# Attention of a decoder step: groups of two query heads of each of two kv heads, on halves of TensorE's array

### Which function is being tuned?

```python
def _gqa_sink_attend(q, k, v, mask, sinks):
    s = jnp.einsum('...qkgd,...skd->...kgqs', q, k, preferred_element_type=jnp.float32) * (HEAD_DIM ** -0.5)
    s = jnp.where(mask, s, -jnp.inf)
    sink = sinks.astype(jnp.float32).reshape(N_KV_HEADS, GROUP)[:, :, None, None]
    m = jnp.maximum(jnp.max(s, axis=-1, keepdims=True), sink)
    p = jnp.exp(s - m)
    p = p / (jnp.sum(p, axis=-1, keepdims=True) + jnp.exp(sink - m))
    return jnp.einsum('...kgqs,...skd->...qkgd', p.astype(v.dtype), v)

def _swa_prompt(q, k, v, sinks):      # blocks of 128 queries see their own and the previous 128 keys
    ...
    o = _gqa_sink_attend(qb, kk, vv, mask[None, :, None, None], sinks)
    return o.reshape(B, L, Q_WIDTH)

def _cross_attend(cq, mk, mv):
    B, L = cq.shape[0], cq.shape[1]
    s = jnp.einsum('blhd,bmhd->bhlm', cq, mk, preferred_element_type=jnp.float32) * (MEM_HEAD_DIM ** -0.5)
    p = jax.nn.softmax(s, axis=-1)
    o = jnp.einsum('bhlm,bmhd->blhd', p.astype(mv.dtype), mv)
    return o.reshape(B, L, MEM_WIDTH)
```

### Which lines change?

A group is now 2 query heads of each of the 2 kv heads of a pair. Scores contract over 64 rows: the lower rows give head s=0 into bank 0, the upper rows s=1 into bank 1, in turn. The products with v give 64 columns each: s=0 into partitions 0 to 63 of bank 6 and s=1 into 64 to 127, in turn, 256 query columns at a time. The result then fills 128 partitions x 256 instead of 64 x 512. The zero-padded key copies kodd and mkodd, the zeroing of mkt and of z's upper keys, and their semaphores are gone; sink values are read with a strided view.

```diff
--- before.py
+++ after.py
@@ -105,9 +105,7 @@
         v = at("v", VV, [P, NB + 1, NKV * HD])
         mkv = at("mkv", VV + 5120, [P, 2, 512])
 
-        kodd = at("kodd", OC + 4160, [P, 2, T])
         mkt = at("mkt", VV + 9216, [P, 2, NMEM])
-        mkodd = at("mkodd", ML + 12288, [P, 2, NMEM])
         probs = [at(f"probs{s}", ML + s * 4096, [P, GRP, 2 * P]) for s in range(2)]
         pt = at("pt", ML + 8192, [P, 2, GRP * P])
         stat = at("stat", TAIL + 512, [P, 2, 8, 4])
@@ -234,7 +232,7 @@
         xt_ps, xt_hi, xt_lo = sem("xt_ps"), sem("xt_hi"), sem("xt_lo")
         z_even, z_out = sem("z_even"), sem("z_out")
         v_out, mkv_out, mkt_ps, mkt_out = sem("v_out"), sem("mkv_out"), sem("mkt_ps"), sem("mkt_out")
-        v_ps, pads, kodd_ok = sem("v_ps"), sem("pads"), sem("kodd_ok")
+        v_ps, pads = sem("v_ps"), sem("pads")
         rot_ps, rot_mul, rot_cos, roped = sem("rot_ps"), sem("rot_mul"), sem("rot_cos"), sem("roped")
         row_ps, row_out, rows_sent = sem("row_ps"), sem("row_out"), sem("rows_sent")
         st_ps, st_out, pool_step, pooled_in = sem("st_ps"), sem("st_out"), sem("pool_step"), sem("pooled_in")
@@ -277,7 +275,13 @@
             + [("mem", b, 0) for b in range(NB)]
         NGR = len(groups)
 
-        MEM_ORDER = (0, 2, 1, 3)
+        def four(x):
+
+            return x.rearrange("p (s j) -> p s j", s=2)
+
+        def sinks(x, h):
+            p, j = h // 2, 2 * (h % 2)
+            return x[:, 8 * p:8 * p + 8].rearrange("p (s j) -> p s j", s=2)[:, :, j:j + 2]
 
         def narrow(g):
 
@@ -626,10 +630,7 @@
                         .then_inc(sm_act, 1)
                 if i == 1:
                     ac.wait_ge(mkt_ps, 1)
-                    ac.wait_ge(pads, 5)
-                    for r, dst in ((0, mkt), (64, mkodd)):
-                        ac.activation(dst[r:r + 64, :, :], ps[r:r + 64, 3, :].rearrange("p (t m) -> p t m", t=2),
-                                      ACT.Copy).then_inc(mkt_out, 1)
+                    ac.activation(mkt[:, :, :], ps[:, 3, :].rearrange("p (t m) -> p t m", t=2), ACT.Copy).then_inc(mkt_out, 1)
                 if i < NKT:
                     ac.wait_ge(kt_ps, i + 1)
                     if i:
@@ -683,13 +684,9 @@
                     ac.wait_ge(o_ps, g)
                     ac.activation(pt[:, 0, :], ps[:, 4, :], ACT.Copy).then_inc(pt_act, 1)
                 ac.wait_ge(o_ps, g + 1)
-                if kind == "swa":
-                    r, p = 64 * (h % 2), h // 2
-                    ac.activation(oahi[r:r + 64, 4 * p:4 * p + 4, b * P:b * P + P],
-                                  ps[r:r + 64, 6, :].rearrange("p (j q) -> p j q", j=4), ACT.Copy).then_inc(o_hi, 1)
-                else:
-                    quadrants(ochi[:, :, b * P:b * P + P],
-                              ps[:, 6, :].rearrange("p (a t q) -> p a t q", a=2, t=2)).then_inc(o_hi, 1)
+                out = oahi[:, 2 * h:2 * h + 2] if kind == "swa" else ochi
+                ac.activation(out[:, :, b * P:b * P + P], ps[:, 6, 0:2 * P].rearrange("p (j q) -> p j q", j=2), ACT.Copy)\
+                  .then_inc(o_hi, 1)
                 sample_exps(g - 1)
                 if g in HALF_A:
                     half_split(0, HALF_A.index(g))
@@ -1059,17 +1056,17 @@
                 if g == 2 * NB:
                     pe.wait_ge(roped, 10)
                 if g == NKV * NB:
-                    pe.wait_ge(mkt_out, 2)
-                for j in range(GRP):
-                    if kind == "swa":
-                        p = h // 2
-                        k0, w = (0, P) if b == 0 else ((b - 1) * P, 2 * P)
-                        q = z[:, ZQ + 4 * p + j, b * P:b * P + P]
-                        k = (kodd[:, p, k0:k0 + w] if h % 2 else z[:, ZK + p, k0:k0 + w])
-                    else:
-                        m, w = MEM_ORDER[j], NMEM
-                        q, k = z[:, ZC + m // 2, b * P:b * P + P], (mkodd if m % 2 else mkt)[:, m // 2, :]
-                    last = pe.matmul(ps[:, j // 2, (j % 2) * 256:(j % 2) * 256 + w], q, k, start=True, stop=True)
+                    pe.wait_ge(mkt_out, 1)
+                for j in range(2):
+                    for s in range(2):
+                        rows = slice(64 * s, 64 * s + 64)
+                        if kind == "swa":
+                            k0, w = (0, P) if b == 0 else ((b - 1) * P, 2 * P)
+                            q, k = z[rows, ZQ + 2 * h + j, b * P:b * P + P], z[rows, ZK + h // 2, k0:k0 + w]
+                        else:
+                            w = NMEM
+                            q, k = z[rows, ZC + j, b * P:b * P + P], mkt[rows, j, :]
+                        last = pe.matmul(ps[:, s, 256 * j:256 * j + w], q, k, start=True, stop=True)
                 last.then_inc(sc_ps, 1)
 
             def sample_keys(n):
@@ -1177,8 +1174,6 @@
 
             pe.wait_ge(rot_mul, 9)
             pe.wait_ge(roped, 6)
-            pe.wait_ge(kodd_ok, 1)
-            pe.wait_ge(pads, 4)
             scores(0)
             rotate(9)
             memory(1, 1)
@@ -1210,14 +1205,17 @@
                     pe.wait_ge(row_out, 3)
                 if kind == "swa":
                     for k in range(nk):
-                        last = pe.matmul(ps[:, 6, :], v[:, b - nk + 1 + k, (h // 2) * P:(h // 2) * P + P], pt[:, k, :],
-                                         start=k == 0, stop=k == nk - 1)
+                        for s in range(2):
+                            c = (2 * (h // 2) + s) * HD
+                            last = pe.matmul(ps[64 * s:64 * s + 64, 6, 0:2 * P], v[:, b - nk + 1 + k, c:c + HD],
+                                             pt[:, k, 2 * s * P:2 * s * P + 2 * P], start=k == 0, stop=k == nk - 1)
                 else:
-                    for j, m in enumerate(MEM_ORDER):
+                    for j in range(2):
                         for k in range(2):
-                            last = pe.matmul(ps[:, 6, j * P:j * P + P],
-                                             mkv[:, k, 256 + (m // 2) * P:256 + (m // 2) * P + P],
-                                             pt[:, k, j * P:j * P + P], start=k == 0, stop=k == 1)
+                            for s in range(2):
+                                c = 256 + (2 * j + s) * HD
+                                last = pe.matmul(ps[64 * s:64 * s + 64, 6, j * P:j * P + P], mkv[:, k, c:c + HD],
+                                                 pt[:, k, (2 * s + j) * P:(2 * s + j) * P + P], start=k == 0, stop=k == 1)
                 last.then_inc(o_ps, 1)
                 sample(g)
 
@@ -1498,8 +1496,7 @@
                     split(N_M + 1, 0, PW)
                 if r == 5:
                     ve.wait_ge(roped, 2)
-                    ve.wait_ge(pads, 2)
-                    ve.tensor_copy(kodd[64:P, :, :], z[64:P, ZK:ZK + 2, :]).then_inc(kodd_ok, 1)
+                    ve.wait_ge(pads, 1)
                     ve.tensor_copy(kns[:, :, :], z[:, ZK:ZK + 2, SEQ:T]).then_inc(qs_ok, 1)
 
             for r in range(9):
@@ -1531,10 +1528,10 @@
                 ve.tensor_reduce(st[:, 0, :], probs[s][:, :, 0:w], AX.X, ALU.max).then_inc(sc_max, 1)
                 ve.wait_ge(sc_max, g + 1)
                 if kind == "swa":
-                    ve.scalar_tensor_tensor(st[:, 1, :], st[:, 0, :], -1.0, nsink[:, 4 * h:4 * h + 4], ALU.mult,
+                    ve.scalar_tensor_tensor(four(st[:, 1, :]), four(st[:, 0, :]), -1.0, sinks(nsink, h), ALU.mult,
                                             ALU.min).then_inc(sc_neg, 1)
                     ve.wait_ge(sc_neg, g + 1)
-                    ve.tensor_tensor(st[:, 2, :], st[:, 1, :], prm[:, 4 * h:4 * h + 4], ALU.add).then_inc(sc_snk, 1)
+                    ve.tensor_tensor(four(st[:, 2, :]), four(st[:, 1, :]), sinks(prm, h), ALU.add).then_inc(sc_snk, 1)
                 else:
                     ve.tensor_scalar(st[:, 1, :], st[:, 0, :], -1.0, None, ALU.mult).then_inc(sc_neg, 1)
 
@@ -1553,15 +1550,11 @@
 
                 kind, b, h = groups[g]
                 ve.wait_ge(o_hi, g + 1)
-                if kind == "swa":
-                    r, p = 64 * (h % 2), h // 2
-                    dst = (slice(r, r + 64), slice(4 * p, 4 * p + 4), slice(b * P, b * P + P))
-                    ve.tensor_tensor(oalo[dst], ps[r:r + 64, 6, :].rearrange("p (j q) -> p j q", j=4),
-                                     oahi[dst].bitcast(F32), ALU.subtract).then_inc(o_lo, 1)
-                else:
-                    dst = (slice(0, P), slice(0, 2), slice(b * P, b * P + P))
-                    quadrants(oclo[dst], ps[:, 6, :].rearrange("p (a t q) -> p a t q", a=2, t=2), ochi[dst])\
-                        .then_inc(o_lo, 1)
+                at_j = 2 * h if kind == "swa" else 0
+                dst = (slice(0, P), slice(at_j, at_j + 2), slice(b * P, b * P + P))
+                hi, lo = (oahi, oalo) if kind == "swa" else (ochi, oclo)
```

(14 more changed lines are left out.)

### What did one profiled run look like?

How to read it: one execution, slowest core, us unless ns; L and a number is a source line. 1 busy time by engine, 2 the same in 40 slices (tenths; PEclk the granted TensorE clock), 3 DMA queues, 4 the chain that set the end, 5 groups by cost and what they waited for, 6 DMA issues and landing times.

```text
span 951.6 us, 13707 instructions
## 1 busy us (share of the span) xinstructions
PE 851.1 (89%) x5330; PEld 753.7 (79%) x5330; DVE 544.0 (57%) x627; ACT 437.9 (46%) x553; POOL 162.7 (17%) x137
## 2 busy tenths in 40 slices
PE   4999988889889899999999998489999999999930
PEld 4999986667669899999999776477888888888820
DVE  3122146766653423333332434759999999999917
ACT  3222222655653323323322213357787788778712
POOL 0095024222221000000000044101111111111012
PEclk9999999999989999999999999589999999999975
DMA  7422212810101221222212453799999999999744
GB/s 284 139 89 88 88 54 75 288 45 1 45 1 54 105 105 67 90 105 105 94 55 76 143 173 101 263 386 406 397 402 391 389 403 392 389 403 389 295 92 132
DMA packets 35563, 180.79 MB, mean 190 GB/s; under 512 B 3591, under 2 KB 11431, under 8 KB 19166
## 3 DMA queue, kind: packets, MB, share of 16 engines
q1 hardware_dynamic: 30278, 161.39, 44.1%
q0 software_dynamic: 5248, 18.91, 7.5%
HBM read 166.78 MB, written 17.94 MB: 194 GB/s over the span
## 4 chain that ended last, share of the span: by engine, by line
PE 82%; DVE 8%; ACT 4%; DMA 3%; issue 2%; POOL 0%; SPq 0%; POOLq 0%; ACTq 0%; DVEq 0%
PE ps L1047 8%; PE ps L1048 8%; PE ps L1049 8%; PE ps L1365 6%; PE ps L1367 6%; PE ps L1366 6%; PE ps L886 4%; PE ps L887 4%; PE ps L888 4%; PE ps L1392 3%; PE ps L1393 3%; PE ps L1394 3%; PE ps L1213 3%; ACT probs L596 2%; PE ps L1353 2%
## 5 line engine op out<-in xcount | busy, mean ns | idle before, releaser
L1819 DVE TENSOR_TENSOR elo<-eraw,ehi 128x2048 fp32r<-128x2048 f32 x96 | 218.1, 2291 | 28.5 <-ACT ehi L763 26.6
L763 ACT ACTIVATE ehi<-eraw 128x2048 fp32r<-128x2048 f32 x96 | 183.0, 1916 | 30.3 <-PE ps L1367 18.3
L1460 DVE TENSOR_TENSOR wlo<-raw,whi 128x2432 fp32r<-128x2432 f32 (+1 forms) x25 | 63.4, 2535 | 153.8 <-ACT whi L515 153.8
L1047 PE MATMUL ps<-xhi,whi 128*128 128x260 f32 x384 | 109.5, 285 | 3.5 <-DVE wlo L1634 3.5
L1048 PE MATMUL ps<-xhi,wlo 128*128 128x260 f32 x384 | 109.2, 284 | 0.0
L1049 PE MATMUL ps<-xlo,whi 128*128 128x260 f32 x384 | 109.0, 284 | 0.0
L1365 PE MATMUL ps<-ehi,xethi 128*128 128x512 f32 x256 | 103.3, 404 | 6.3 <-issue 5.0
L1367 PE MATMUL ps<-elo,xethi 128*128 128x512 f32 x256 | 101.3, 396 | 0.0
L1366 PE MATMUL ps<-ehi,xetlo 128*128 128x512 f32 x256 | 101.1, 395 | 0.0
L515 ACT ACTIVATE whi<-raw 128x2432 fp32r<-128x2432 f32 (+1 forms) x25 | 52.3, 2094 | 90.1 <-PE ps L1049 90.1
L1047 PEld LDWEIGHTS ps<-xhi,whi 128*128 128x128 f32 x384 | 73.0, 190 | 3.7 <-DVE wlo L1634 3.7
(11 more groups left out here) (342 smaller groups left out, 1868.8 us busy)
## 6 DMA issues: line engine op xcount, KB each, us to landing
eraw<-w_gate_in SPq DMA_DIRECT2D x32, 1024.0 KB, 21.6
eraw<-w_up_in SPq DMA_DIRECT2D x32, 1024.0 KB, 22.4
eraw<-w_down_in SPq DMA_DIRECT2D x32, 1024.0 KB, 23.8
raw<-wm_in SPq DMA_DIRECT2D x16, 1216.0 KB, 5.3
raw<-wz_in SPq DMA_DIRECT2D x8, 1024.0 KB, 6.0
raw<-wo_in SPq DMA_DIRECT2D x4, 1024.0 KB, 5.1
h_dram<-hall POOLq DMA_DIRECT2D x5, 416.0 KB, 3.6
f_dram<-h_dram SPq DMA_DIRECT2D x1, 2080.0 KB, 21.3
```

What stands on the lines that cost most here:

```text
L763: ac.activation(ehi[s % 3][:, :], eraw[s][:, :], ACT.Copy).then_inc(ehi_ok, 1)
L1047: pe.matmul(out, cols(whi[s], q), mh, start=k == 0, stop=False)
L1819: ve.tensor_tensor(elo[s % 3][:, :], eraw[s][:, :], ehi[s % 3][:, :].bitcast(F32), ALU.subtract)\
```

### How long did it take before?

| what | value |
|---|---|
| median of 3 runs | 948.7 us |
| profiled execution: its own time, its span | 953.48 us, 951.6 us |
| TensorE matmul busy over the span | 851.1 us (89%) |
| VectorE busy | 544.0 us (57%) |
| ScalarE busy | 437.9 us (46%) |
| GpSimd busy | 162.7 us (17%) |
| mean granted TensorE clock | 0.95 |
| chain that ended last, share of TensorE | 82% |

### Faster or slower?

About level: a run takes 0.39% less time than it did.

The changed kernel took 946.53 us (median of 20 runs, 939.70 to 948.79) against 949.07 us for the one before (20 runs, 947.77 to 953.36). The ratio of the two sets of runs is 0.9961, 95% interval 0.9950 to 0.9972: 3.7 us faster by this ratio (2.5 between the two medians), where 16 had been forecast. The profiled runs flatter the change: their spans are 951.6 and 943.3 us, 8.3 apart, since the profiled run of before was among its slowest. Inside a trace only what is clear of that is read here.

What follows compares the result with a forecast made beforehand. TensorE was the nearest thing to a bound in the twenty attention groups; gains of 14, 4 and 1.5 us made 19, less 3 for new waits: 16, so 932.5 us, range 923 to 945.

Steps and rivals of the forecast that it cites:

- Do the halves overlap?: Scores and products with v: if row and column halves both overlap, each group loses about 0.95 + 0.98 us.
- The cost of changing the array's form: TensorE, each group: perhaps 0.3 us lost to changing the array's form four times, an estimate.
- The period at the high clock: Attention groups, product to product: 5.5 to 5.8 us expected, 1.2 us less for each of twelve groups.
- Copy and subtraction: Off TensorE, result copy (0.59 us) and its subtraction (0.69 us) halve their columns: 0.2 and 0.3 us less.
- The sum: Whole kernel: 14 for twelve groups, 4 for memory groups, 1.5 for dropped work, 19; less 3 for new waits, 16 us.
- the four memory groups: Memory groups of the attention, taken as TensorE-bound: 1 us less each, 4 us.
- the zeroing and the copy that go: On the chain: dropped zeroing (0.97 us) and second copy of the memory keys (0.59 us), 1.5 us less.
- new waits: Whole kernel: 3 us taken off the 19 us gain for waits the change may bring.
- the way to a slower kernel: TensorE idles more, a third of groups at low clock, about 5 us more each, halves not overlapping: near 965 us; slower 0.06.

### Why was the prediction wrong: the freed time was paid back at half the clock?

**The main cause.** The change frees TensorE, TensorE then runs more of the attention at 1.2 in place of 2.4 GHz, and this gives most of the gain back. The forecast was 16 us; 3.7 us were measured by the ratio of the runs (0.9961, 0.9950 to 0.9972; medians 949.07 and 946.53 us). The mean granted clock from 150 to 310 us, the stretch of the attention, fell from 0.96 to 0.84, which is from about 13 to about 51 us at the low level. With extra matmuls, whose results nobody uses, in TensorE's waits, the clock of that stretch was 0.95 and the changed kernel took 0.9894 of before; with more of them 0.9858, that is 13.5 us less than before, though one profiled run of that kernel still had 0.90. The same extra matmuls in the kernel before changed nothing (0.9995). And the kernel before with half the score and product columns left out, all on the full array, had 54 us at the low clock and was no faster (1.0008): the low clock comes with the missing work, not with the use of half the array.

In the Trainium skill, the page "TensorE: Matmul & The Clock Gate", Part 1: The HAM clock gate, says that "the default state is throttled, and activity releases the throttle". These runs agree with it in direction: 0.84 without and 0.95 with the extra activity in the changed kernel.

**Do the halves overlap? Right.** It was inferred from one small matmul pair on column halves; for halves of the rows no row of the trace stood behind it, so that part was a guess that came true. Scores went from 1.89 to 1.13 us and products from 1.96 to 1.08 us a group, with as many columns as before, and the score matmuls start in pairs, about 215 ns from pair to pair, where one started every 216 ns. The page "TensorEngine Tiling (Array Packing)" of the Trainium skill, under Key Properties, lets different tiles load and multiply in parallel; the trace agrees with these numbers.

**The cost of changing the array's form: too small.** 0.3 us a group was put down for it, as an estimate. At the high clock the scores took 1.13 in place of 0.95 us, the product 1.08 in place of 0.98 (0.95 and 0.98 are half of the old times), and the small matmuls of the sample rows behind the product 0.98 in place of 0.79: 0.47 us in all. That the form is the reason for these was not tested apart.

**The period at the high clock: near.** From product to product 5.5 to 5.8 us was forecast, a fall of 1.2. In one pair of groups with sample work it went from 6.73 to 5.79 us, a fall of 0.94: 1.64 us less of scores and products, of which 0.19 us went to the slower sample matmuls, 0.40 us to a wait for VectorE's subtraction, and about 0.1 us to what lies between. Once the scores took only 1.13 us, the chain went past them, over VectorE's work between the transposes and the next product. Over the twelve full groups at the high clock the fall was 0.88 us each (the table below). Copy and subtraction shrank by 0.21 and 0.30 us, as forecast (0.2 and 0.3).

**The sum: the failed step.** It multiplied the gain of the high-clock period by all groups, 14 us for twelve of them, added 4 us for the four memory groups and 1.5 us for the zeroing and the copy that go, and took off 3 us for "new waits". The term that was missing is the clock. The traces have it by stretches, from the start of one product with v to that of a later one (us, and the granted clock):

| stretch | before | changed | before, extra matmuls | changed, extra matmuls |
|---|---|---|---|---|
| first six full groups | 40.2 (0.96) | 41.1 (0.83) | 40.4 (1.00) | 35.8 (1.00) |
| other six full groups | 41.3 (0.96) | 35.1 (0.95) | 41.3 (1.00) | 35.2 (1.00) |
| memory groups, first to last product | 30.0 (0.94) | 30.7 (0.83) | 30.0 (0.94) | 32.2 (0.79) |

With extra matmuls in both kernels, which puts both at the full clock here, the twelve full groups gain 10.6 us; 14 less the 3 for new waits was 11. In the change as it stands they gain 5.3 us, as the first six lose 0.9. The memory groups, put at 4 us, gained nothing in either pair, and here part of the stretch was at the low clock in all four. Only between the last two, where both kernels ran at the full clock, did the period fall, from 8.41 to 7.78 us, 0.63 in place of 1 us. The first product came 2.0 us earlier (1.5 forecast). At the low clock eight transposes take 1.72 in place of 0.89 us and eight small matmuls 1.80 in place of 0.98; one group lasted 9.93 us, where it had taken 8.28 before and took 7.72 in the changed kernel with extra matmuls. The prediction did name the mechanism, but only as the way to a slower kernel, tied to the halves not overlapping, for a third of the groups, and with 6% on it. The trace of before already had the warning: after 3 us in which TensorE waited at 205 to 208 us, the 1.96 us product took 3.45 us. A change that takes work from TensorE in every group had to have this in its likeliest case.

**The rest.** The changed kernel with the most extra matmuls came 13.5 us below before (10.7 to 16.2). By the stretches above, the worth at a full clock is about 15 us, an estimate: 10.6 for the full groups, 2.0 for the earlier start, 0.63 for each of the four memory groups. So the forecast 16 us was not far off for a high clock, though no run held the clock high all through, and the exact size stays open.

### What carries over to other kernels?

Where TensorE is the near bound and the engines behind it are close, price a cut of its work at both clocks: read the granted clock by stretches, see what it does behind each wait, and ask whether the change makes more or longer waits. If a cut of TensorE's work shows up as less gain than its microseconds, compare the granted clock before looking for a new wait; a control that adds unused matmuls in the waits, to both kernels, separates the two. Busy time is no guide to it: here TensorE's fell by only 10.4 us up to the end of the attention, while 19.7 us of scores and products had gone from the twelve full groups.

### What did the hardware show that was not expected?

- Added work made the kernel faster: 178 extra matmul instructions brought the ratio from 0.9961 to 0.9894.
- The halves need not be in turn. With all matmuls of one half ahead of those of the other, scores and products took 1.14 and 1.09 us a group, against 1.13 and 1.08 in turn. Their score matmuls start in pairs too, 13 ns apart.
- The clock fell also behind a stretch with TensorE busy for 24.9 of 27 us, with no wait of a product over 0.89 us in it (the changed kernel with the most extra matmuls), so a busy engine by the profile is not proof against it.
